# Value pages fetched earlier, state updates in another place, and a final norm by tokens, in a one-core decoder step

**Profiler page.** How to read it: one execution, slowest core, us unless ns; L and a number is a source line. 1 busy time by engine, 2 the same in 40 slices (tenths; PEclk the granted TensorE clock), 3 DMA queues, 4 the chain that set the end, 5 groups by cost and what they waited for, 6 DMA issues and landing times.

```text
span 913.7 us, 18618 instructions
## 1 busy us (share of the span) xinstructions
PE 847.9 (93%) x6984; PEld 720.0 (79%) x6984; DVE 485.5 (53%) x965; ACT 317.9 (35%) x503; POOL 100.1 (11%) x180
## 2 busy tenths in 40 slices
PE   6599999999999999989999867797999999999996
PEld 3298989898997998977777634343769999999995
DVE  2645454544346577547676576544166554564423
ACT  1533333333324345544445510002045343333311
POOL 2000000000011001033223222323110000000010
PEclk9799999999999999999999978979999999999998
DMA  9977878785445482268888698869966544544201
GB/s 317 366 260 269 308 243 306 242 313 179 168 178 184 166 296 93 77 205 283 273 280 300 211 346 291 302 231 373 383 200 196 184 142 143 178 161 174 80 1 52
DMA packets 122469, 204.50 MB, mean 224 GB/s; under 512 B 7564, under 2 KB 56998, under 8 KB 122274
## 3 DMA queue, kind: packets, MB, share of 16 engines
q1 hardware_dynamic: 109760, 166.00, 53.2%
q0 software_dynamic: 11328, 37.27, 11.8%
q10 hardware_dynamic: 1314, 0.30, 0.2%
HBM read 198.65 MB, written 4.88 MB: 223 GB/s over the span
## 4 chain that ended last, share of the span: by engine, by line
PE 84%; DMA 5%; DVE 4%; issue 2%; SPq 2%; ACT 2%; POOLq 1%; POOL 0%; DVEq 0%; ACTq 0%
PE bank L744 19%; PE bank L746 19%; PE bank L745 19%; PE bank L708 9%; PE bank L1259 4%; PE bank L984 3%; PE bank L1024 2%; PE bank L726 2%; DMA kv<-in_cache_v 2%; DMA wring<-in_w_ada 2%; SPq L601 1%; PE bank L792 1%; DMA kv<-in_w_out 1%; PE bank L1149 1%; ACT L1308 1%
## 5 line engine op out<-in xcount | busy, mean ns | idle before, releaser
L744 PE MATMUL bank<-hn_rounded,kv_rounded 128*128 128x288 f32 x928 | 278.5, 300 | 11.5 <-DVE wring_rounded L1607 7.2
L745 PE MATMUL bank<-xs_rounded,kv_rounded 128*128 128x288 f32 x928 | 276.0, 297 | 0.0
L746 PE MATMUL bank<-hn_rounded,wring_rounded 128*128 128x288 f32 x928 | 275.1, 296 | 0.0
L1607 DVE TENSOR_TENSOR wring_rounded<-wring,kv_rounded 128x1024 fp32r<-128x1024 f32 (+1 forms) x164 | 187.2, 1194 | 90.7 <-ACT kv_rounded L1341 90.6
L1341 ACT CAST kv_rounded<-wring 128x1024 fp32r<-128x1024 f32 (+1 forms) x164 | 158.2, 1026 | 187.4 <-PE bank L746 115.1
L744 PEld LDWEIGHTS bank<-hn_rounded,kv_rounded 128*128 128x128 f32 x928 | 176.1, 190 | 21.7 <-issue 14.6
L746 PEld LDWEIGHTS bank<-hn_rounded,wring_rounded 128*128 128x128 f32 x928 | 176.9, 191 | 0.0
L745 PEld LDWEIGHTS bank<-xs_rounded,kv_rounded 128*128 128x128 f32 x928 | 176.6, 190 | 0.0
L744 PE MATMUL bank<-region_rounded,kv_rounded 128*128 128x288 f32 x352 | 104.3, 296 | 0.5 <-DVE modT L1596 0.5
L745 PE MATMUL bank<-region_rounded,kv_rounded 128*128 128x288 f32 x352 | 103.8, 295 | 0.0
L746 PE MATMUL bank<-region_rounded,wring_rounded 128*128 128x288 f32 x352 | 103.5, 294 | 0.0
(11 more groups left out here) (259 smaller groups left out, 902.0 us busy)
## 6 DMA issues: line engine op xcount, KB each, us to landing
wring<-in_ffn_up SPq DMA_DIRECT2D x44, 1024.0 KB, 7.8
wring<-in_w_ada SPq DMA_DIRECT2D x36, 1024.0 KB, 10.8
wring<-in_ffn_down SPq DMA_DIRECT2D x16, 1024.0 KB, 7.4
kv<-in_cache_v SPq DMA_DIRECT2D x64, 256.0 KB, 4.8
kv<-in_cache_v POOLq DMA_DIRECT2D x64, 256.0 KB, 5.0
wring<-in_w_in SPq DMA_DIRECT2D x14, 1024.0 KB, 7.9
kv<-in_cache_k SPq DMA_DIRECT2D x44, 256.0 KB, 4.5
kv<-in_cache_k POOLq DMA_DIRECT2D x44, 256.0 KB, 4.6
```

What stands on the lines that cost most here:

```text
L744: nc.tensor.matmul(out, hi, rhs_hi, start=start, stop=False)
L745: nc.tensor.matmul(out, hi, rhs_lo, start=False, stop=False)
L746: return nc.tensor.matmul(out, lo, rhs_hi, start=False, stop=stop)
L1607: v.tensor_tensor(wringR[:, slot, c, :], wring[:, slot, c, :], whiR[:, rounded_at(u), c, :], ALU.subtract).then_inc(s_wlo, 1)
```

**Timings so far.**

| what | value |
|---|---|
| median of three runs | 916.07 us (914.92 to 916.57) |
| the profiled execution | 915.32 us, span 913.7 us |
| TensorE busy | 847.9 us (93% of the span) |
| VectorE busy | 485.5 us (53%) |
| ScalarE busy | 317.9 us (35%) |
| GpSimd busy | 100.1 us (11%) |
| read from HBM | 198.65 MB |
| mean granted TensorE clock | 0.964 of full speed |

**Task.**

```python
h = x + 1/2 * g1 * SwiGLU_1(norm(x))
h = h + g2 * concat(gated_delta(hn), block_attention(hn)) @ w_out
h = h + 1/2 * g3 * SwiGLU_2(norm(h))
# delta rule, per token:
S_t = exp(g_t) * (I - beta_t k_t k_t^T) S_{t-1} + beta_t k_t v_t^T;  o_t = S_t^T q_t
# attention of a sample: top 3 of 8 past blocks of 256 keys, and the own tokens
p = softmax(concat([l_sel, l_own]));  out = p_sel @ v_sel + p_own @ v_own
# end
y = h * rsqrt(mean(h * h) + 1e-6) * final_norm_w
```

**Modification.** There are four parts. The first block of values (quads 0 and 1) gets a buffer of its own, `early`, over attention buffers that are no longer used, and is asked for right after the last keys; later quads keep the four quads of `kv`. The states' loads, with the wait for the normalised keys before them, move from behind quad 4 to behind quads 7 and 9. The samples' state products and updates (`up`) leave levels 4 and 5 and go between the steps of the last chain; the scaling of the first attention half (`scaled(0)`) moves to the end of level 3, and the stores of the states now wait for the output weights. The final norm sums squares by tokens on GpSimd and with one-column matmuls, transposes `h` times the norm weight as its chunks come, and scales by token in the copies from the banks. The two halves of the output weights also change places in `kv`, and key pages share semaphores in pairs.

```diff
+        early = shaped(wflat[:, 6912:6912 + 4096], 8, 512)
...
-        wo = [kv[:, 4 - 4 * g:8 - 4 * g].rearrange("p a b n -> p (a b) n") for g in range(2)]
+        wo = [kv[:, 4 * g:4 * g + 4].rearrange("p a b n -> p (a b) n") for g in range(2)]
...
         def v_page(q, x):
 
-            at = 4 * v_quad(q) + x
+            if q < 2:
+                return early[:, 4 * q + x, :]
+            at = 4 * (q % 4) + x
             return kv[:, at // 2, at % 2, :]
...
-                    4: [("up", k) for k in range(4)], 5: [("up", k) for k in range(4, 8)]}.get(l, [])
...
-            out += [("W", 1), ("U0",), ("S1",), ("V1",), ("o0",), ("o1",), ("S2",)] + [("rms", hh) for hh in range(HG)]
+            ups = [[("up", 2 * k), ("up", 2 * k + 1)] for k in range(4)]
+            out += [("W", 1), ("U0",)] + ups[0] + [("S1",)] + ups[1] + [("V1",), ("o0",)] + ups[2] + ups[3]
+            out += [("o1",), ("S2",)] + [("rms", hh) for hh in range(HG)]
...
             k_step(eng, half, 15, 8 * 15)
-            for q in range(4):
-                eng.wait_ge(s_kt, 8 * 15 if q < 2 else 8 * 16)
-                v_step(eng, half, q, 8 * (q // 2))
-            for k in range(4):
-                eng.wait_ge(s_PV, k + 1)
-                v_step(eng, half, k, 16 + 8 * (k // 2))
-                if states and k == 0:
+            eng.wait_ge(s_pav, HM)
+            eng.wait_ge(s_okv, 16 * 6)
+            for q in range(2):
+                v_step(eng, half, q)
+            for q in range(2, 12):
+                if q < 6:
+                    eng.wait_ge(s_kt, 8 * 15 if q < 4 else 8 * 16)
+                else:
+                    eng.wait_ge(s_PV, q - 3)
+                v_step(eng, half, q)
+                if states and q == 7:
                     eng.wait_ge(s_qkn, 1)
                     eng.wait_ge(s_lev, 2 * NBLK + 1)
                     eng.wait_ge(s_own, 1)
-                if states:
-                    eng.dma_start(st[k], a["state_gdn"][0, :, k].rearrange("b k v -> k b v")).then_inc(s_st, 16)
-            with eng.Fori(2, 8) as i:
+                if states and q in (7, 9):
+                    for k in (q - 7, q - 6):
+                        eng.dma_start(st[k], a["state_gdn"][0, :, k].rearrange("b k v -> k b v")).then_inc(s_st, 16)
+            with eng.Fori(3, 8) as i:
                 for k in range(4):
                     eng.wait_ge(s_PV, i * 4 + (k - 3))
-                    v_step(eng, half, k, i * 16 + 8 * (k // 2))
+                    v_step(eng, half, 4 + k, i * 16 + 8 * (k // 2))
...
             pool.wait_ge(*copied(("up", 7)))
+            for k in range(2):
+                pool.wait_ge(s_wo[1][k], 16)
             for hh in range(HG):
                 pool.dma_start(o["gdn_sample"][0, :, hh].rearrange("b k v -> k b v"), st[hh]).then_inc(s_out, 16)
             square(2)
-            square(3)
+            for c in range(KD - 1):
+                pool.wait_ge(s_h, KD * 3 + c + 1)
+                nc.gpsimd.tensor_tensor(xs[:, c, :], h[:, c, :], h[:, c, :], ALU.mult).then_inc(s_acc, 1)
+                if c:
+                    pool.wait_ge(s_acc, 2 * c)
+                    nc.gpsimd.tensor_tensor(xs[:, c, :], xs[:, c, :], xs[:, c - 1, :], ALU.add).then_inc(s_acc, 1)
...
+            def state_products(hh):
+
+                pe.wait_ge(s_vx, 1)
+                for half in range(2):
+                    rows = slice(NS * hh, NS * hh + NS)
+                    mm(bank(("up", 2 * hh + half))[:, :], KDc[rows, 8, :], VX[rows, 4 * half:4 * half + 4, :].rearrange("p a b -> p (a b)"),
+                       start=True, stop=True).then_inc(s_gp, 1)
...
             level5()
-            sample(5)
             level6()
...
             m.then_inc(s_gp, 1)
+            state_products(0)
             values(12)
...
             m.then_inc(s_gp, 1)
+            state_products(1)
             values(13)
...
+            state_products(2)
             values(14)
+            state_products(3)
...
-            sumsq(3)
-            for q in range(6):
-                t, half = q % 3, q // 3
-                pe.wait_ge(s_hn, KD * 3 + 4 * half + 4)
...
+            for c in range(7):
+                y_transposed(c)
+            pe.wait_ge(s_acc, 2 * (KD - 1) - 1)
+            token_sums(KD - 2, True)
+            pe.wait_ge(s_sq, 3 * KD + 1)
+            token_sums(KD - 1, False).then_inc(s_ss, 1)
+            y_transposed(7)
...
-            norm(3)
-            for t in range(0, 6, 2):
...
+            for c in range(KD):
+                if c == KD - 1:
+                    fn(pab[:, 3:4], eps[0:8, :], ACT.Ln)
+                act.wait_ge(s_h, KD * 3 + c + 1)
+                if c == KD - 1:
+                    fn(xs[:, c, :], h[:, c, :], ACT.Square).then_inc(s_sq, 1)
+                fn(hn[:, c, :], h[:, c, :], ACT.Copy, scale=nw[:, 24 + c:25 + c]).then_inc(s_hw, 1)
+            act.wait_ge(s_ss, 4)
+            fn(rtok[:, 0:2], ps[7][:, 0:2], ACT.Ln, scale=1.0 / D, bias=eps[:, 0:1])
...
+            for t in range(3):
+                n = NS if t == 2 else P
+                fn(ytok[0:n, t, 0:512], ps[4 + t][0:n, :], ACT.Copy, scale=rtok[0:n, t:t + 1]).then_inc(s_y[0], 1)
...
             def values(n):
-                if n == NBLK + 1:
-                    scaled(0)
...
+                    if l == 3:
+                        scaled(0)
                     return
...
             values(12)
+            state_update(0)
             v.tensor_copy(S1, grp3(filled(("S1",)), 0)).then_inc(s_ge, 1)
             values(13)
+            state_update(1)
...
             values(14)
+            for hh in (2, 3):
+                state_update(hh)
             v.tensor_copy(goT[:, :, P:SEQ], grp3(filled(("o1",)), 0)).then_inc(s_ge, 1)
...
-            norm(3)
...
+            dve.wait_ge(s_rstd, 4)
+            dve.wait_ge(s_yT, 2)
+            for t in range(3):
+                n = NS if t == 2 else P
+                v.tensor_scalar(ytok[0:n, t, 512:1024], ps[t][0:n, :], rtok[0:n, t:t + 1], None, ALU.mult).then_inc(s_y[1], 1)
```

More of the change, by code:

```diff
@@ L51 @@
 KVR = 8
-KU = 12
 PHASE = NB * NBLK
@@ L177, in build_program @@
         eps = sb("eps", [P, 1])
+        rtok = sb("rtok", [P, 3])
         cT = sb("cT", [P, KD, 32])
@@ L217, in build_program @@
         pa(4096)
-        ktok = pa(3, 512)
         vtok = pa(3, 512)
         psS = pa(2, 384)
+        pa(512)
+        ktok = pa(3, 512)
+        cout = pa(CC * P)
         psP = pa(2, 384)
@@ L223, in build_program @@
         cgat = pa(CC, 27)
-        cout = pa(CC * P)
         patt = pa(32)
+        early = shaped(wflat[:, 6912:6912 + 4096], 8, 512)
         sc8 = shaped(tail, 3, TOK)
@@ L405, in build_program @@
         s_qbd = sem("s_qbd_ready")
-        s_kv = [[sem(f"s_kv{i}_page{y}_landed") for i in range(KU)] for y in range(2)]
+        s_kv = [[sem(f"s_kpair{i}_page{y}_landed") for i in range(6)] for y in range(2)]
+        s_ve = [sem(f"s_early_values_half{y}_landed") for y in range(2)]
         s_vq = [[sem(f"s_vquad{i}_half{y}_landed") for i in range(4)] for y in range(2)]
@@ L429, in build_program @@
         s_yT = sem("s_y_transposed")
+        s_hw = sem("s_h_weighted")
+        s_acc = sem("s_squares_summed")
         s_y = [sem(f"s_y_half{i}_copied") for i in range(2)]
@@ L478, in rounded_at @@
         def rounded_at(u):
-            return (u + (u >= S1ST)) % 2
+            return u % 2
         def quarter(t, q):
@@ L509, in k_unit, with v_landed @@
             return kv[:, 4 * slot + x] if slot < 2 else shaped(extra[:, 2 * x:2 * x + 2, :].rearrange("p a b -> p (a b)"), 2, 512)
-        def v_quad(q):
-            return (q + 2) % 4
         def v_page(q, x):
-            at = 4 * v_quad(q) + x
+            if q < 2:
+                return early[:, 4 * q + x, :]
+            at = 4 * (q % 4) + x
             return kv[:, at // 2, at % 2, :]
+        def v_landed(half, q):
+            if q < 2:
+                return s_ve[half], 64
+            return s_vq[half][q % 4], 32 * ((q + 2) // 4)
         cache = [a["cache_k"][0].rearrange("n p h d -> n p (h d)"), a["cache_v"][0].rearrange("n p h d -> n p (h d)")]
         def sample_steps(l):
-            return {1: [("W", 2)], 2: [("us",), ("ws",)], 3: [("os",)],
-                    4: [("up", k) for k in range(4)], 5: [("up", k) for k in range(4, 8)]}.get(l, [])
+            return {1: [("W", 2)], 2: [("us",), ("ws",)], 3: [("os",)]}.get(l, [])
         def steps():
@@ L550, in k_step, with v_step @@
             for x in range(4):
-                page(eng, table + 2 * x + y, k_unit(k % 3, x)[:, y, :], 0, s_kv[y][4 * (k % 3) + x])
-        def v_step(eng, half, q, table):
+                page(eng, table + 2 * x + y, k_unit(k % 3, x)[:, y, :], 0, s_kv[y][2 * (k % 3) + x // 2])
+        def v_step(eng, half, q, table=None):
             for x in (2 * half, 2 * half + 1):
-                page(eng, table + 2 * x + q % 2, v_page(q, x), 1, s_vq[half][v_quad(q)])
```

(54 more changed lines are left out.)

**After the run.** New time over old: 0.9874, so faster.

The changed kernel takes 902.89 us (four runs, 899.60 to 903.25) against 915.70 us for the kernel before on the same chip; the ratio is 0.9874, with a 95% interval of 0.9852 to 0.9897, so the change saves 1.3% of the time. The profiled execution took 902.92 us, its span is 901.3 us, 12.4 us shorter than before. TensorE is busy for 840.8 us (93%), VectorE for 481.7 us, ScalarE for 322.0 us, GpSimd for 104.3 us, and 198.65 MB are read from HBM as before. The mean granted clock is 0.972.

The account below looks back on a forecast made before the run. TensorE, 93% busy, was taken as the bound, with gains only where it waits: 12.1 us less 2.6 given back, net 9.5 us in the values stage, plus 3.5 in the tail, 13.0 us; forecast 903.0 us, range 898.5 to 908.5.

Parts of the forecast that it names:

- The long wait for value pages: Values stage, 531 to 538.7 us: pages asked for late behind the sync queue's state load come in time; 4.1 us won.
- The scaling one step earlier: Values stage: scaling the first half one step earlier removes about 1.7 of TensorE's 2.1 us wait for it.
- The updates moved out of the levels: Levels 5 and 6: moving state updates and products takes about 6.3 us off the chain; 2.6 us given back.
- The end: After the last FFN matmul: transposes start at once, sums shrink, norm becomes a scale; 10.6 against 13.9 us, 3.5 gained.
- The way to the other side: Values stage: levels' gain turns wholly into page waits, moved updates lengthen the last chain; about 919 us, slower 0.03.

**Why the prediction was right in sum and off in its steps.**

The forecast was 903.0 us and the time 902.89. That the sum came out so well is luck. The forecast gain was 13.0 us and the traces show 12.4: the move of the state updates came out 4.8 us worse than forecast, the end 1.9 us better, and small differences along the way add up to 2.3 us more.

**What made the time.** Two things did: the sync queue no longer holds back value pages behind a state load (4.7 us up to level 1, the first level of the delta rule's inverse), and the transposes at the end follow the FFN matmuls at once (5.4 us in the tail). By the traces, about 6 us were won in the stage where the value pages stream beside the delta rule, and about 5 us after the last FFN matmul. With only the old end put back, the changed kernel took 906.32 us. By the ratios to the kernel before, the timed runs so give the stage 8.0 us and the end 3.6 us, with about 3 us of uncertainty on each.

**The long wait for value pages: right.** The forecast said that a wait of 7.5 us came from the sync queue, which stood before a state load, waiting for the normalised keys, with the next page behind it; and that VectorE would then bound the stretch, so that 4.1 us would be won. The stretch became 4.7 us shorter. With the states' loads put back to their old place and the early buffer kept, a wait of 6.2 us returned; with those loads moved alone, in the kernel before, it fell to 1.6 us. The early buffer did not make this gain. Taken alone, though, that edit brought 1.6 us in time (0.2 to 3.1) with the four loads in a row, and 1.9 us (0 to 3.7) with the loads two by two. Page waits further on explain a part of what is missing: 2.6 us at the fifth block of values in the first of these runs, 4.5 instead of 3.3 us behind 580 us in the second. The Trainium skill, page "DMA: Bandwidth & Descriptors", section "Anatomy of one DMA — SWDGE (gpsimd) path", says that DMA engines do not wait on semaphores and that any such wait happens on the issuing sequencer before dispatch. The wait here is on the sync queue and not on GpSimd; the trace agrees there, with 9.3 us in which the sync queue issued nothing in the run with the loads put back.

**The scaling one step earlier: right by the trace.** Scaling the first attention half earlier was forecast to save 1.7 us; TensorE's wait for it fell from 2.1 to 0.3 us. No run took this edit alone.

**The updates moved out of the levels: the step that failed.** The samples' state products (TensorE) and updates (VectorE) moved from levels 4 and 5 into the last chain. The forecast was that 6.3 us would leave the levels and 2.6 us come back in the last chain, since the products would partly fill waits and value pages would limit the faster chain. The two rows named for the 6.3 us, a wait of 3.6 and products of 3.79 us, add up to 7.4; the forecast does not say what it took off. Measured, 3.5 us were won between block 8 of the values, which stands just ahead of the old place, and the last chain. The wait of 3.6 us for VectorE did not simply go: where the products had stood, TensorE now waits for VectorE twice, 1.5 us each. Block 8 also waits 1.4 us for a page, and the levels ran at a mean granted clock of 0.67 from 581 to 596 us (0.73 in the like stretch before, 588 to 607 us). Then 4.6 us went back up to `rms`, the end of the last chain, and not to pages, for which the last chain did not wait at all. It was TensorE itself: four places with products of 1.98 us each, 7.9 us, of which only 2.8 us fell into former page waits. So from block 8 to `rms` 1.1 us were lost in the traces where 3.7 us of gain were forecast. With the updates put back into the levels and all else new, the kernel took 901.34 us, within the noise of the changed kernel's time.

The only price of the products that the forecast names is a row in which eight records took 3.79 us, at a granted clock of 0.50. At full clock eight take 1.99 us where they belong to two heads, and four take the same 1.98 us where they belong to one head. Each head's products use 32 rows of the array; those of two heads ran side by side, those of one head in turn. The move had split them by heads. With the pairs made of two heads, a place took 1.13 us, 3.4 us less in all four, and the kernel 898.77 us. By the ratios that is 2.7 us less than the changed kernel, at the edge of what the runs can tell apart. The pairing is thus 3.4 of the 7.9 us; the rest is the work itself. The Trainium skill, page "TensorEngine Tiling (Array Packing)", section "Key Properties", says that different tiles can load weights and multiply in parallel; these numbers agree.

**The end: the mechanism right, the size too small by the traces.** The forecast gave 6.1 us to transposes and sums on TensorE, 2.5 us to logarithm and exponential and 2 us to copies, 10.6 us against 13.9, and 3.5 us of gain in all. The transposes and sums took 2.29 and 1.20 us, the other two 2.0 and 2.1, together 7.6 us. The old transposes, 24 in 5.10 us, were taken as their price, but those ran after 4.1 us of idle TensorE at a granted clock of 0.55; begun right behind the FFN matmuls, they ran at 1.00. Of the 6.3 us won up to the last copy, 0.9 went back behind it, as the stores took 4.5 us to the end of the span instead of 3.5. So in the traces the end became 5.4 us shorter than before, and it is 4.7 us shorter than with the old end put back. The timed runs, with 3.6 us, cannot tell 3.5 from 5.4.

**The way to the other side** was that the levels' gain turns wholly into page waits and the moved updates lengthen the last chain, 919 us. Its own terms give 915 us when the end's 3.5 us are kept (916.07 less 4.1, 1.7 and 3.5, plus twice 4.22). It did not come: the page waits of the stage fell from 11.9 to 1.4 us, and the transfers still had room in the first part of the last chain (102 GB/s from 600 to 603 us, 227 from 603 to 606). The last chain did grow, by 4.6 us, but by TensorE's products and not by VectorE's updates.

What stays open is how the stage's gain divides between the states' later loads and the rest: no run took the early buffer, the earlier scaling, the exchanged halves of the output weights or the later stores of the states alone.

**What to carry to other kernels.**

Look at what stands ahead of a late transfer in the program order of the queue that issues it; here a wait for the normalised keys ahead of a state load held back the value pages behind it, and TensorE stood for 7.5 us. When work is moved between engines' chains, price it at the clock and in the grouping that it will have, not from the row that shows it in its old place; and ask what the work filled there, as the waits that it hid come to light (here twice 1.5 us). Small matmuls that use 32 rows of the array are best put next to ones that use other rows; here that took a place from 1.98 to 1.13 us.

**What the runs showed of the hardware.**

Two FP32 products of 32 x 128 with 512 columns took 1.98 us where both use the same 32 rows of the array and 1.13 us where they use different ones, both at a granted clock of 1.00. FP32 transposes of 128 x 128 followed each other every 0.11 us (21 in 2.29 us) right behind the FFN matmuls, at a granted clock of 1.00, and every 0.21 us (24 in 5.10 us) behind an idle stretch of 4.1 us, at 0.55. State loads of 512 KB, issued four in a row while 357 GB/s were moving, held the sync queue for up to 4.7 us each; spread between pages, at 335 GB/s in the kernel before, they took 0.4 to 1.3 us each. Two by two, as in the changed kernel, three took 0.4 to 0.6 us and one 2.4 us.
